# Attention values of two key/value heads per matmul in a fused decoder-layer step on eight cores

## The chip, the cores and the metric

One Trainium2 chip, all eight cores, each running the same program on its own share of the tokens. There is no exchange between the cores. The metric is the device time, in microseconds, of the slowest core. Each core has a matrix engine (TensorE, PE in the profile), VectorE (DVE), ScalarE (ACT), GpSimd (POOL) and a DMA-issuing SyncE (SP).

## The reference, cut to what matters

One decoder layer over 256 prompt tokens and 8 sequences of 4 sample tokens. A gated recurrence and a sliding-window attention run side by side on one normalised input projection; their outputs are concatenated, multiplied by `w_out`, and followed by a SwiGLU block. The part that is changed is the product of the attention probabilities with the values:

```python
p = sink_softmax(s, sink)                         # 16 query heads in 4 groups
o = jnp.einsum('bnhgqs,bnshd->bnqhgd', p, vb)     # h: 4 key/value heads, g: 4 query heads each, d: 64
...
xp = xp + jnp.concatenate([oa, ob], axis=-1) @ w_out[l]
```

Query head 4h+g reads the values of key/value head h. The 16 heads of 64 columns are rows 1024 to 2047 of `w_out`.

## The kernel before

Each core owns 40 tokens (32 of the prompt, 8 of the samples: two sequences of 4) and recomputes what it needs of the 128 tokens ahead of them. Nearly all of the work is one stream of 195 weight slabs of 128 x 2048 fp32 (1 MB). Slab i goes through these steps:

- SP loads it into `raw[i % 6]` (L326), after the sixth slab before it has been split (`low_done`).
- ACT copies it, rounded, to `wh` (L463, "high").
- DVE writes the remainder to `wl` (L742, "low").
- PE multiplies with `wh` and then with `wl`, in single-pass fp32r matmuls of 512 moving columns.

Around the slabs, each engine runs a list written out by hand: `before(i)` on PE, `at(i)` on ACT, DVE and POOL hold the small work that goes ahead of slab i on that engine, and each engine executes its list strictly in order. What crosses engines waits on semaphores. The stages are slabs 0 to 7 (forget gate), 8 to 11 (keys and values), 12 to 19 (attention queries), 20 to 27 (recurrence queries), 28 to 35 (gate), 36 to 43 (`S_I`: recurrence values, for two token tiles, so 16 high and 8 low matmuls a slab), 44 to 59 (`w_out`), then the SwiGLU block.

The work around the change, in the order of each engine:

- PE ahead of slab 32 turns the probabilities (L1232 to L1237); ACT ahead of slab 34 copies them to `probs_ta`, `probs_tb` and `s_probs_t` (L589 to L592).
- PE ahead of slab 34: `attention_values()`, which ends by raising `pv_done`; then `level_sums(2)` (L1184), then slab 34 (high L1113, low L1116). Ahead of slab 35: `level_sums(3)` and `level_turned(0)` (L1273). Ahead of slab 36: `level_sums(4)`, `level_turned(1)`, `level_products(0)` (L1282), then the wait for `att_done`, and the first slab of `S_I` (L1101 high, L1105 low), which takes banks 2 and 3.
- ACT ahead of slab 36: an exponential (L616) that needs `level_sums(2)`, the copy of the turned levels (L622) that needs `level_turned(0)`, the sigmoid of `silu(2, 0)` (L706, with its table load), then high(36). Ahead of slab 37: the copy of the attention output from PSUM bank 3 to `att` (L600), which waits for `pv_done` and raises `att_done`.
- DVE ahead of slab 34: the products of L916 to L920 and level 0 (L936, L937), then low(34). Ahead of slab 35: level 1, then a wait for `pv_done`, then `block_sum(4)` (L760), then low(35).
- POOL ahead of slab 32 waits for `pv_done` to clear `qt_s` (L420).

The attention values are plain fp32 matmuls, and each of them stands as two instructions in the profile. The 40 matmuls run over 4 key/value heads and 2 parities of the query head: stationary the 64 value columns of one head, moving the 64 (prompt) or 16 (samples) probability columns of two of the four query heads, so that `att` comes out with two heads of 64 rows in each 128-row chunk, in the order of `w_out`'s rows.

Of the kernel before, what the change touches and what calls it, by code (L numbers as in the profile page):

```python
# [29 lines left out]
ACT = mybir.ActivationFunctionType  # L30
# [3 lines left out]
P = 128  # L34
D = 2048
KD = D // P
SEQ, NB, LS = 256, 8, 4
OWN_P = SEQ // CORES
SB = 2
OWN = OWN_P + SB * LS  # L40
# [3 lines left out]
BH, KVH, G, HD = 16, 4, 4, 64  # L44
# [4 lines left out]
B_KEYS = WIN - A_PREV  # L49
# [13 lines left out]
SLAB = 2048  # L63
# [9 lines left out]
COLS = 8  # L73
# [100 lines left out]
def layer_kernel(nc, x_a, x_b, n_a, n_b, cache_k, cache_v, state_in, gains_d, heads_d, lower_d, sinks_d, table_d, weights,  # L174
# [5 lines left out]
    with ExitStack() as ctx:  # L180
        def sb(name, shape, dt=F32):
            return ctx.enter_context(nc.sbuf_tensor(name, shape, dt))
# [14 lines left out]
        kv_a = sb("kv_a", [P, 512])  # L197
        kv_b = sb("kv_b", [P, 512])
# [23 lines left out]
        bank = [ctx.enter_context(nc.psum_tensor(f"bank{i}", [P, 512], F32)) for i in range(8)]  # L222
# [29 lines left out]
        c_v = reg_s[:, 0, SB * 256:2 * SB * 256].rearrange("p (b c) -> p b c", b=SB)  # L252
# [4 lines left out]
        probs_ta = va[1][:, 0:512].rearrange("p (k r) -> p k r", k=KVH)  # L257
        probs_tb = va[1][:, 512:1024].rearrange("p (k r) -> p k r", k=KVH)
        kT = reg_s0[:, 0:2 * KEYS].rearrange("p (n s) -> p n s", n=2)
        s_kT = reg_s0[:, 2 * KEYS:2 * KEYS + 2 * S_KEYS].rearrange("p (n s) -> p n s", n=2)  # L260
        att = reg_s0[:, 0:8 * OWN].rearrange("p (c t) -> p c t", c=8)
        qT_p = ga[:, 8 * OWN:8 * OWN + 8 * OWN_P]
        qT_s = ga[:, 8 * OWN + 8 * OWN_P:16 * OWN]
        s_probs_t = ga[:, 16 * OWN:16 * OWN + 3 * P].rearrange("p (n r) -> p n r", n=3)
# [26 lines left out]
        s = {n: ctx.enter_context(nc.semaphore(n)) for n in names}  # L291
# [158 lines left out]
        def _(act):  # L450
# [38 lines left out]
            def at(i):  # L489
# [37 lines left out]
                if i == 19:  # L527

                    act.wait_ge(s["k_made"], 2)
                    for t in range(2):  # L530
                        act.wait_ge(s["cum_done"], t + 1)
                        for n in range(2):
                            ins = nc.scalar.activation(w_end[t][:, BLK * n:BLK * n + BLK], bank[4 + 2 * t + n][:, :], ACT.Exp)
# [11 lines left out]
                if i == 24:  # L545
                    act.wait_ge(s["eb_done"], 1)
                    act.wait_ge(s["kb_done"], 1)
                    for n in range(2):
                        ins = nc.scalar.activation(w_b[0:OWN, BLK * n:BLK * n + BLK], bank[6 + n][0:OWN, :], ACT.Exp)
# [14 lines left out]
                if i == 27:  # L564
# [4 lines left out]
                    for n in range(2):  # L569
                        ins = nc.scalar.activation(  # L570
                            qT_s[:, 32 * n:32 * n + 32].rearrange("p (b g l) -> p g b l", b=SB, g=G),
                            turned[:, G * n:G * n + G, OWN_P:OWN].rearrange("p g (b l) -> p g b l", b=SB), ACT.Copy)
# [24 lines left out]
                    silu(0, (i - 28) // 4, qa)  # L597
                if i == 37:
                    act.wait_ge(s["pv_done"], 1)
                    nc.scalar.activation(att, bank[3][:, 0:8 * OWN].rearrange("p (c t) -> p c t", c=8), ACT.Copy)\  # L600
                        .then_inc(s["att_done"], 1)
                if i in (41, 45):
                    j = (i - 41) // 4
                    act.wait_ge(s["used"], S_I + PER * (j + 1))
# [30 lines left out]
                if i == 48:  # L635
                    act.wait_ge(s["s0_done"], 1)
                    for n in range(2):
                        ins = nc.scalar.activation(reg_s0[:, BLK * n:BLK * n + BLK], bank[6 + n][:, :], ACT.Copy)
# [6 lines left out]
                if i == 50:  # L645
                    act.wait_ge(s["o_done"], 1)
                    for h in range(AH):
                        if h == 4:
                            act.wait_ge(s["od_done"], 1)
                        ins = nc.scalar.activation(w_b[0:OWN, P * h:P * h + P], bank[4 + h // 4][0:OWN, P * (h % 4):P * (h % 4) + P],  # L650
                                                   ACT.Square, accum_out=ors[0:OWN, h:h + 1])
# [31 lines left out]
                if i in GATE_AT:  # L683
                    c = GATE_AT.index(i)
                    low_part(6 + 2 * c, S_FFN + FFN_BLOCKS[c][0], 2 * c % 4)
                if i - 1 in GATE_AT:
                    c = GATE_AT.index(i - 1)
# [4 lines left out]
                if i in UP_AT:  # L692
                    c = UP_AT.index(i)
                    low_part(7 + 2 * c, S_FFN + FFN_BLOCKS[c][1], (2 * c + 1) % 4)
                c, j = divmod(i - S_FFN - 14, 8)
# [19 lines left out]
            for i in range(N_SLABS):  # L715
                if i:
                    at(i)
                    high(i)
                    if i < 4:
                        x_high(2 * i)  # L720
                        x_high(2 * i + 1)
                else:
                    x_high(0)
                    first_part(0)
                    x_high(1)
                    for k in range(1, PIECES):
                        first_part(k)
                if i in Y_ADD:
                    last_part(Y_ADD.index(i))
# [350 lines left out]
        def _(pe):  # L1080
            mm = nc.tensor.matmul
# [156 lines left out]

            def attention_values():
                pe.wait_ge(s["pt_copied"], 1)  # L1240
                out = bank[3][:, 0:8 * OWN].rearrange("p (c t) -> p c t", c=8)
                for k in range(KVH):
                    v = slice(256 + HD * k, 256 + HD * k + HD)
                    vc = slice(HD * k, HD * k + HD)
                    for par in range(2):
                        d = slice(HD * par, HD * par + HD)

                        def of(p):
                            return p.rearrange("p (m r t) -> p m r t", m=2, r=2)[:, :, par, :]

                        def of_s(p):
                            return p[:, 32 * k:32 * k + 32].rearrange("p (b m r l) -> p m r b l", b=SB, m=2, r=2)[:, :, par]

                        o = out[d, 2 * k:2 * k + 2, 0:OWN_P]
                        mm(o, kv_a[:, v], of(probs_ta[:, k, :]), start=True, stop=False)
                        mm(o, kv_b[0:B_KEYS, v], of(probs_tb[0:B_KEYS, k, :]), start=False, stop=True)
                        o = out[d, 2 * k:2 * k + 2, OWN_P:OWN].rearrange("p m (b l) -> p m b l", b=SB)
                        for b in range(SB):
                            mm(o, c_v[:, b, vc], of_s(s_probs_t[:, b, :]), start=(b == 0), stop=False)
                        ins = mm(o, kv_a[OWN_P:OWN, v], of_s(s_probs_t[OWN_P:OWN, SB, :]), start=False, stop=True)  # L1260
                ins.then_inc(s["pv_done"], 1)

            def level_turned(u):
# [93 lines left out]
            def before(i):  # L1357
# [17 lines left out]
                if i == 34:  # L1375
                    attention_values()
# [23 lines left out]
            for i in range(N_SLABS):  # L1400
# [46 lines left out]
                elif i < S_DN:  # L1447
                    c, up = divmod((i - S_FFN) // PER, 2)
# [21 lines left out]
def weight_slabs(w_in, w_out, w_gate, w_up, w_down):  # L1470

    def column_block(w, c0):
        return w[:, c0:c0 + BLK].reshape(PER, 4, P, BLK).transpose(0, 2, 1, 3).reshape(PER, P, SLAB)

    def by_columns(rows):

        return rows.reshape(2, 4, P, D // BLK, BLK).transpose(3, 0, 2, 1, 4).reshape(COLS, P, SLAB)

    out = [column_block(w_in, c0) for c0 in W_IN_ORDER]
    out += [w_out[COLS * P:].reshape(-1, P, SLAB), by_columns(w_out[:COLS * P])]  # L1480
    for c in range(NC):
        pair = [column_block(w_gate, BLK * c), column_block(w_up, BLK * c)]
        out += pair if c else [pair[up][q:q + 1] for up, q in FIRST_PAIR]
    out += [w_down[:-COLS * P].reshape(-1, P, SLAB), by_columns(w_down[-COLS * P:])]
    return np.ascontiguousarray(np.concatenate(out))
# [68 lines left out]
```

## Time and profile before

| | |
|---|---|
| median of 3 runs | 732.54 us (732.13 to 735.19) |
| the profiled execution | 731.86 us |
| its slowest core, number 4, first to last instruction | 730.0 us |
| spans of the eight cores | 723.1 to 730.0 us |
| PE, DVE, ACT busy on core 4 | 570.8, 567.4, 470.4 us |

All rows below are of core 4, the slowest. Times are counted from the first instruction of that core. PE busy time is the matmuls, PEld the loads of the stationary operand. "[3.85 <-issue]" behind a row is the idle time of that engine just before it, and what ended it; "PEclk" is the granted TensorE clock as a share of full speed (0.5 is 1.2 GHz, 1.0 is 2.4 GHz).

### The profile page before, as it was taken

Reading aid. Unit: us, or ns where it says so; the run is one execution under the profiler, and the core shown is the slowest. Engines: PE = TensorE matmul, PEld = TensorE weight load, DVE = VectorE, ACT = ScalarE, POOL = GpSimd, SP = SyncE. Lnnn points to the kernel's source line nnn. Section 1 sums busy time; section 2 is a strip of 40 time slices with the busy share of each in tenths; the row PEclk is TensorE's granted clock in tenths of the full one; section 3 lists DMA queues with packets and bytes.
Section 4 is the critical chain, followed back from the end, with each engine's and each line's share of the span. In section 5 each row is a group of like instructions: output and inputs, shape, how many; then the busy total and the mean of one; then the engine's idle time right before and its main releaser. Section 6 shows DMA issues by size and latency. Waiting matters only on the chain.

```text
span 730.0 us, 6618 instructions; the slowest of 8 cores (723.1 to 730.0 us)
## 1 busy us (share of the span) xinstructions
PE 570.8 (78%) x2411; PEld 371.4 (51%) x2411; DVE 567.4 (78%) x448; ACT 470.4 (64%) x407; POOL 17.9 (2%) x32
## 2 busy tenths in 40 slices
PE   4959986898999996886978776677777758666775
PEld 3737654565677764543655443344434435343433
DVE  3625897968577776898998978888888878777777
ACT  4357785859355367688765656777666766666664
POOL 1201000000000010000000000000000000000000
PEclk9979998779799999799998989999999989999999
DMA  8998878888453698999999999999999999999993
GB/s 212 295 332 269 264 249 298 273 260 285 132 173 116 178 290 251 284 317 343 343 331 323 325 328 331 345 348 341 331 331 344 344 349 335 325 350 345 342 331 119
DMA packets 34360, 213.23 MB, mean 292 GB/s; under 512 B 5741, under 2 KB 6445, under 8 KB 9832
## 3 DMA queue, kind: packets, MB, share of 16 engines
q1 hardware_dynamic: 32744, 207.59, 86.3%
q0 software_dynamic: 1584, 5.23, 2.8%
q8 instruction: 19, 0.31, 0.2%
q14 instruction: 13, 0.11, 0.1%
HBM read 210.79 MB, written 2.90 MB: 293 GB/s over the span
## 4 chain that ended last, share of the span: by engine, by line
DMA 37%; PE 26%; DVE 20%; ACT 8%; issue 6%; SPq 2%; DVEq 0%; ACTq 0%
DMA raw<-in_weights 37%; DVE wl L742 15%; PE bank L1101 7%; ACT wh L463 7%; PE bank L1105 3%; PE bank L1116 3%; PE bank L1113 2%; PE bank L1139 1%; PE bank L1127 1%; PE bank L1164 1%; PE bank L1136 1%; DVE reg_s L1008 1%; PE bank L1273 1%; PE bank L1124 1%; SPq L320 1%
## 5 line engine op out<-in xcount | busy, mean ns | idle before, releaser
L742 DVE TENSOR_TENSOR wl<-raw,wh 128x2048 fp32r<-128x2048 f32 x192 | 438.0, 2288 | 115.4 <-ACT wh L463 90.4
L463 ACT ACTIVATE wh<-raw 128x2048 fp32r<-128x2048 f32 x191 | 362.9, 1910 | 155.4 <-DMA raw<-in_weights 134.2
L1116 PE MATMUL bank<-wl,own_s 128*104 128x512 f32 x448 | 138.6, 434 | 77.2 <-DVE wl L742 77.0
L1116 PEld LDWEIGHTS bank<-wl,own_s 128*104 128x104 f32 x448 | 74.3, 181 | 136.6 <-DVE wl L742 116.3
L1113 PE MATMUL bank<-wh,own_s 128*104 128x512 f32 x448 | 135.6, 428 | 8.1 <-ACT wh L463 8.0
L1101 PE MATMUL bank<-wh,reg_x 128*128 128x512 f32 (+1 forms) x320 | 85.1, 422 | 20.9 <-ACT wh L456 9.3
L1113 PEld LDWEIGHTS bank<-wh,own_s 128*104 128x104 f32 x448 | 77.9, 181 | 42.7 <-ACT wh L463 8.9
L1101 PEld LDWEIGHTS bank<-wh,reg_x 128*128 128x128 f32 (+1 forms) x320 | 61.4, 196 | 39.3 <-ACT wh L456 9.3
L1127 PE MATMUL bank<-wl,reg_x 128*104 128x512 f32 x144 | 42.6, 419 | 27.4 <-DVE wl L742 27.4
L1127 PEld LDWEIGHTS bank<-wl,reg_x 128*104 128x104 f32 x144 | 22.4, 172 | 46.9 <-DVE wl L742 41.3
L1124 PE MATMUL bank<-wh,reg_x 128*104 128x512 f32 x144 | 41.4, 411 | 5.5 <-DVE ga L760 5.4
L1105 PE MATMUL bank<-wl,reg_x 128*128 128x512 f32 (+1 forms) x160 | 39.7, 390 | 0.0
L1124 PEld LDWEIGHTS bank<-wh,reg_x 128*104 128x104 f32 x144 | 24.2, 174 | 17.4 <-DVE ga L760 5.8
L1105 PEld LDWEIGHTS bank<-wl,reg_x 128*128 128x128 f32 (+1 forms) x160 | 28.9, 181 | 7.6
L476 ACT ACTIVATE parts<-bank 40x512 f32<-40x512 f32 x28 | 16.5, 589 | 9.1 <-PE bank L1116 8.8
L622 ACT ACTIVATE lv_t<-bank 128x320 f32<-128x320 f32 x10 | 4.3, 433 | 26.1 <-PE bank L1273 26.1
L936 DVE TENSOR_TENSOR reg_h<-qa,qb 40x512 f32<-40x512 f32 x10 | 6.8, 681 | 10.9 <-PE bank L1273 9.6
L1139 PE MATMUL bank<-wl,reg_x 128*104 128x512 f32 x32 | 9.4, 415 | 7.0 <-DVE wl L742 7.0
L1136 PE MATMUL bank<-wh,own_s 128*104 128x512 f32 x32 | 11.3, 486 | 3.6 <-DVE own_s L992 3.6
L1139 PE MATMUL bank<-wl,own_s 128*104 128x512 f32 x32 | 10.6, 461 | 2.4 <-DVE wl L742 2.4
L760 DVE TENSOR_TENSOR ga<-bank,parts 40x512 f32<-40x512 f32 x13 | 8.8, 677 | 3.9 <-issue 3.9
L616 ACT ACTIVATE qb<-bank 40x512 f32<-40x512 f32 x10 | 5.9, 587 | 7.8 <-PE bank L1184 7.7
(280 smaller groups left out, 437.4 us busy)
## 6 DMA issues: line engine op xcount, KB each, us to landing
raw<-in_weights SPq DMA_DIRECT2D x191, 1024.0 KB, 13.9
reg_h<-in_x_a SPq DMA_DIRECT2D x4, 256.0 KB, 9.3
raw<-in_weights SPq DMA_DIRECT2D x4, 256.0 KB, 7.5
reg_h<-in_x_b SPq DMA_DIRECT2D x4, 256.0 KB, 9.8
reg_s<-in_state_in POOLq DMA_DIRECT2D x2, 512.0 KB, 8.1
sample_state<-reg_s POOLq DMA_DIRECT2D x2, 512.0 KB, 10.7
const<-in_c_all SPq DMA_DIRECT2D x1, 769.0 KB, 19.2
qa<-in_n_a SPq DMA_DIRECT2D x1, 512.0 KB, 21.0
```

Of the source, the lines that this page charges most:

```text
L463: nc.scalar.activation(wh[:, i % WH, :], raw[:, i % RAW, :], ACT.Copy).then_inc(high_done, 1)
L476: nc.scalar.activation(parts[0:OWN, n % 2, :], bank[b][LOW:STAT, :], ACT.Copy).then_inc(s["lo_done"], 1)
L742: tt(wl[:, i % WL, :], raw[:, i % RAW, :], wh[:, i % WH, :].bitcast(F32), ALU.subtract).then_inc(low_done, 1)
L760: ins = tt(to, bank[b][0:OWN, :], parts[0:OWN, n % 2, :], ALU.add)
L1101: mm(out[t], x[t][:, 4 * q + k, rows[t]], hi[:, k, :], start=(q == 0 and k == 0 and x is xh), stop=False)
L1105: ins = mm(out[t], xh[t][:, 4 * q + k, rows[t]], lo[:, k, :], start=False, stop=(q == 3 and k == 3))
L1113: mm(bank[b][0:STAT, :], own_s[:, slot[4 * q + k], :], hi[:, k, :], start=(q == 0 and k == 0), stop=False)
L1116: ins = mm(bank[b][0:STAT, :], own_s[:, slot[4 * q + k], :], lo[:, k, :], start=False, stop=(q == 3 and k == 3))
L1124: mm(bank[n][0:STAT, :], stat, hi[:, n, :], start=first, stop=False)
L1127: ins = mm(bank[n][0:STAT, :], stat, lo[:, n, :], start=False, stop=False)
L1136: mm(bank[n][0:STAT, :], stat[:, 4 * half + k, :], hi[:, k, :], start=False, stop=False)
L1139: ins = mm(bank[n][0:STAT, :], stat[:, 4 * half + k, :], lo[:, k, :], start=False, stop=(half == 1 and k == 3))
```

## The change

The values of two neighbouring key/value heads (2m and 2m+1) become one stationary operand of 128 columns, and all probability columns of both heads are moved against it: 2 x 128 for the prompt, 64 for the samples. The output of head pair m goes to bank 2+m. Only half of it is meant: rows 0 to 63 with the columns of head 2m, rows 64 to 127 with those of head 2m+1. Ten matmuls stand for 40. ACT then picks the wanted quarters with eight copies in place of one. In `att`, a chunk now holds one query head of head 2m above the same query head of head 2m+1, and the host permutes the rows of `w_out` to match.

```diff
@@ ACT, ahead of slab 37
                     act.wait_ge(s["pv_done"], 1)
-                    nc.scalar.activation(att, bank[3][:, 0:8 * OWN].rearrange("p (c t) -> p c t", c=8), ACT.Copy)\
-                        .then_inc(s["att_done"], 1)
+                    for m in range(2):
+                        for r in range(2):
+                            rows = slice(HD * r, HD * r + HD)
+                            chunk = att[rows, 4 * m:4 * m + 4, :]
+                            nc.scalar.activation(chunk[:, :, 0:OWN_P],
+                                                 bank[2 + m][rows, P * r:P * r + P].rearrange("p (g t) -> p g t", g=G), ACT.Copy)
+                            ins = nc.scalar.activation(
+                                chunk[:, :, OWN_P:OWN].rearrange("p g (b l) -> p g b l", b=SB),
+                                bank[2 + m][rows, 2 * P + 32 * r:2 * P + 32 * r + 32]
+                                .rearrange("p (b g l) -> p g b l", b=SB, g=G), ACT.Copy)
+                    ins.then_inc(s["att_done"], 1)
@@ PE, attention_values()
                 pe.wait_ge(s["pt_copied"], 1)
-                out = bank[3][:, 0:8 * OWN].rearrange("p (c t) -> p c t", c=8)
-                for k in range(KVH):
-                    ...
-                    for par in range(2):
-                        ...
-                        mm(o, kv_a[:, v], of(probs_ta[:, k, :]), start=True, stop=False)
-                        mm(o, kv_b[0:B_KEYS, v], of(probs_tb[0:B_KEYS, k, :]), start=False, stop=True)
-                        ...
-                        for b in range(SB):
-                            mm(o, c_v[:, b, vc], of_s(s_probs_t[:, b, :]), start=(b == 0), stop=False)
-                        ins = mm(o, kv_a[OWN_P:OWN, v], of_s(s_probs_t[OWN_P:OWN, SB, :]), start=False, stop=True)
+                for m in range(2):
+                    v = slice(256 + P * m, 256 + P * m + P)
+                    vc = slice(P * m, P * m + P)
+
+                    o = bank[2 + m][:, 0:2 * P].rearrange("p (k r) -> p k r", k=2)
+                    mm(o, kv_a[:, v], probs_ta[:, 2 * m:2 * m + 2, :], start=True, stop=False)
+                    mm(o, kv_b[0:B_KEYS, v], probs_tb[0:B_KEYS, 2 * m:2 * m + 2, :], start=False, stop=True)
+                    o = bank[2 + m][:, 2 * P:2 * P + 64]
+                    r = slice(64 * m, 64 * m + 64)
+                    for b in range(SB):
+                        mm(o, c_v[:, b, vc], s_probs_t[:, b, r], start=(b == 0), stop=False)
+                    ins = mm(o, kv_a[OWN_P:OWN, v], s_probs_t[OWN_P:OWN, SB, r], start=False, stop=True)
                 ins.then_inc(s["pv_done"], 1)
@@ host, weight_slabs()
-    out += [w_out[COLS * P:].reshape(-1, P, SLAB), by_columns(w_out[:COLS * P])]
+    heads_paired = w_out[COLS * P:].reshape(2, 2, G, HD, D).transpose(0, 2, 1, 3, 4)
+    out += [heads_paired.reshape(-1, P, SLAB), by_columns(w_out[:COLS * P])]
```

## Rows read from the trace of the kernel before

**Rows 1.** The page: the DMA slices, and the shares of the chain that ended last.
```profile
DMA  8998878888453698999999999999999999999993
...
DMA 37%; PE 26%; DVE 20%; ACT 8%; issue 6%; SPq 2%; DVEq 0%; ACTq 0%
```

**Rows 2.** Chain that ended last, 140 to 260 us: start, length, what.
```profile
177.94 1.18 PE bank L1116 x4
...
194.80 0.03 ACT lv_t L622
...
198.98 0.42 ACT reg_s L600
...
199.44 5.53 PE bank L1101 x16
...
208.72 3.86 PE bank L1101 x16
212.57 1.81 PE bank L1105 x8
...
256.69 1.92 ACT wh L463
```

**Rows 3.** Groups by line, 179.0 to 189.9 us: two of four groups of matmuls.
```profile
L1259 PE MATMUL bank<-ga,reg_s 128*64 128x16 f32 x32 | 4.0, 244 | 0.0
...
L1260 PE MATMUL bank<-ga,kv_a 8*64 8x16 f32 x16 | 2.7, 244 | 0.0
```

**Rows 4.** PE in order of time, 158 to 208 us: start, length, line.
```profile
165.52 1.08 PE L1113 MATMUL bank<-wh,own_s 128*104 128x512 f32 x4
...
189.82 0.65 PE L1184 MATMUL bank<-own_lf,sums 128*40 128x512 f32 x1
190.27 1.91 PE L1113 MATMUL bank<-wh,own_s 128*104 128x512 f32 x4
...
199.44 5.53 PE L1101 MATMUL bank<-wh,reg_x 128*128 128x512 f32 x16 [1.38 <-ACT reg_s L600]
```

**Rows 5.** Stretches of one us: busy PE, PEld, DVE, ACT, POOL; PEclk; DMA.
```profile
183.00:184.00 1.00, 1.00 (x10) 0.76 (x9) 1.00 (x1) 0.00 (x0) 0.00 (x0) 0.79 0.34 131
...
193.00:194.00 1.00, 1.00 (x4) 0.30 (x2) 0.00 (x0) 0.00 (x0) 0.00 (x0) 0.59 0.06 8
...
200.00:201.00 1.00, 1.00 (x5) 0.81 (x4) 1.00 (x1) 0.99 (x2) 0.00 (x0) 0.82 0.03 8
```

**Rows 6.** DVE and ACT in order of time, 177 to 200 us.
```profile
182.65 2.27 DVE L742 TENSOR_TENSOR wl<-raw,wh 128x2048 fp32r<-128x2048 f32 x1
...
189.99 0.68 DVE L760 TENSOR_TENSOR ga<-bank,parts 40x512 f32<-40x512 f32 x1 [3.85 <-issue]
190.51 0.59 ACT L616 ACTIVATE qb<-bank 40x512 f32<-40x512 f32 x1 [7.73 <-PE bank L1184]
```

**Rows 7.** Chain, other stretches: the nearest matmuls to those that are added.
```profile
104.65 7.14 PE bank L1164 x16
...
154.98 2.29 PE bank L1212 x16
...
262.20 3.57 PE bank L1302 x32
```

**Rows 8.** ACT in order of time, 207 to 222 us: small copies from PSUM.
```profile
215.27 0.44 ACT L622 ACTIVATE lv_t<-bank 128x320 f32<-128x320 f32 x1 [4.09 <-PE bank L1273]
215.61 0.28 ACT L630 ACTIVATE kv_b<-bank 128x32 f32<-128x32 f32 x2
215.76 0.46 ACT L631 ACTIVATE qt_t<-bank 128x320 f32<-128x320 f32 x1
```

**Rows 9.** Stretches of ten us (columns as in rows 5), and what SP waited for.
```profile
260.00:270.00 10.00, 9.31 (x61) 7.29 (x60) 8.12 (x8) 6.39 (x6) 0.26 (x1) 1.00 0.99 278
...
280.00:290.00 10.00, 5.71 (x26) 2.95 (x24) 9.48 (x6) 9.55 (x8) 0.00 (x0) 0.97 0.68 200
...
SPq L326 <- DVE wl L742: 601.4, 180, 14.4
```

More of the change, by code:

```diff
@@ L1240, in attention_values @@
                 pe.wait_ge(s["pt_copied"], 1)
-                out = bank[3][:, 0:8 * OWN].rearrange("p (c t) -> p c t", c=8)
-                for k in range(KVH):
-                    v = slice(256 + HD * k, 256 + HD * k + HD)
-                    vc = slice(HD * k, HD * k + HD)
-                    for par in range(2):
[L1246 to L1254, printed above, removed]
-                        mm(o, kv_a[:, v], of(probs_ta[:, k, :]), start=True, stop=False)
-                        mm(o, kv_b[0:B_KEYS, v], of(probs_tb[0:B_KEYS, k, :]), start=False, stop=True)
-                        o = out[d, 2 * k:2 * k + 2, OWN_P:OWN].rearrange("p m (b l) -> p m b l", b=SB)
-                        for b in range(SB):
-                            mm(o, c_v[:, b, vc], of_s(s_probs_t[:, b, :]), start=(b == 0), stop=False)
-                        ins = mm(o, kv_a[OWN_P:OWN, v], of_s(s_probs_t[OWN_P:OWN, SB, :]), start=False, stop=True)
+                for m in range(2):
[9 more added lines that the diff above has]
+                    ins = mm(o, kv_a[OWN_P:OWN, v], s_probs_t[OWN_P:OWN, SB, r], start=False, stop=True)
                 ins.then_inc(s["pv_done"], 1)
```

## The prediction

> **What bounds the kernel now.** I read the views from wide to narrow. The page comes first. Its chain that ended last is 37% DMA and 26% PE, and its DMA slices show nearly full transfers from about 260 us to the end, with a hole of 4 to 6 tenths at 180 to 260 us [rows 1]. So the kernel has a long tail bound by transfers, and a middle in which something else holds the transfers back. SP's own waits say what: the loads waited 601.4 us in all for DVE's low part, that is for a free `raw` buffer, and not for anything else of weight [rows 9]. A load starts when compute frees its buffer. If compute gets through the middle earlier, the saturated tail starts earlier and ends earlier by as much.
>
> Next, the chain in the stretch around the change. The reader is to see that it never leaves PE from 177.94 to 194.77 us, then goes over ACT (L622 at 194.80, L600 at 198.98), and is back on PE from 199.44 to 256.3 us [rows 2]. The attention values lie in the first part. They begin when the low matmuls of slab 33 have let them through, at 179.06, and end at 189.89, where the following L1184 takes over in the chain; its record starts at 189.82 [rows 4]. That is 10.83 us for 80 instructions: four groups, of 32, 16, 16 and 16, with no idle time inside (the first and the last of them stand in [rows 3]). They are small: 16 or 64 moving columns. The clock matters too: it drops from 1.0 to 0.5 during 183 to 184 us and comes back only in 193 to 194 us [rows 5], so the second half of the attention values and slab 34 ran at 1.2 GHz. Four matmuls of 512 columns took 1.91 us there, against 1.08 us at full clock [rows 4].
>
> Last, who waited. DVE sat idle 3.85 us before L760; the row says "issue", but the code has a wait for `pv_done` there. ACT sat idle 7.73 us before L616, which needs the L1184 behind the attention values [rows 6].
>
> **What goes.** The 80 instructions, 10.83 us on PE, all of them on the chain.
>
> **What comes on PE.** Ten matmuls, 20 instructions: 8 with 256 moving columns and 12 with 64, all with 128 stationary columns. The trace has plain fp32 instructions with 128 stationary columns: 512 moving columns took 7.14/16 = 0.446 us each, 128 took 3.57/32 = 0.112 us each, and 3 moving columns, where only the load of the stationary side is left, took 2.29/16 = 0.143 us each, partly at the low clock [rows 7]. I take half of 0.446 for 256 columns and 0.112 for 64, as the load side, not the moving side, is the floor: 8 x 0.22 + 12 x 0.112 = 3.1 us. Below, nothing excludes half the small ones: 8 x 0.22 + 12 x 0.056 = 2.4 us. Above, with loads that do not overlap the stream (0.143 us more for each): 3.1 + 20 x 0.143 = 6.0 us. At the low clock, 8 x 0.43 + 12 x 0.22 = 6.1 us.
>
> The wider stationary side is the point against this change. The Trainium skill, "TensorE: Matmul & The Clock Gate", section "LDWEIGHTS (loading the stationary operand)", says that the load takes time by the number of columns, whatever the depth: 107 ns for 128 columns, 53 ns for 64. This case's 0.143 us with 3 moving columns agrees with it in kind. Laid end to end with the streams, that gives an estimate of 4.5 us in place of my 3.1. By it the slack of the next paragraph shrinks from 1.5 to 0.1 us, which is the reason to name unoverlapped loads among what could make the forecast wrong.
>
> **Which wait ends last then.** With 3.1 us, PE is through at 182.2. L1184 (0.3) and the four high matmuls of slab 34 (3.86/16 = 0.24 each at full clock [rows 2], so 0.95) end at 183.4. The low matmuls need low(34), which DVE runs from 182.65 to 184.92 [rows 6], whatever PE does. So PE waits 1.5 us, and any price of the attention values up to 4.6 us costs nothing at all. From 184.96: low 1.15, L1184 0.26, `level_turned(0)` 0.6, so 187.0. ACT has long finished L616. From L622 to L600 it took 198.98 - 194.80 = 4.18 us [rows 2] (the table load, the sigmoid, high(36)), all of it ACT's own work that was not waiting: L600's place is reached at 187.0 + 4.18 = 191.2. The sigmoid needs `block_sum(4)`; DVE, no longer held by `pv_done`, begins it where its idle time began (189.99 - 3.85 = 186.1 [rows 6]) and is through at 186.8, in time.
>
> **What comes on ACT.** Eight copies in place of one of 0.42 us. Two copies of 32 columns passed in 0.15 us (215.61 to 215.76), one of 320 columns in 0.34 (215.27 to 215.61) [rows 8]. So 32 columns cost 0.075 each, and 128 columns, on the line between the two, 0.165: 4 x 0.075 + 4 x 0.165 = 0.96, and 0.1 until the last is written: 1.05 us, 0.65 more than now. Below: no dearer than the 0.42. Above: eight times a whole one, 8 x 0.34 = 2.7 us. The row of 32 columns is of the same kind as the new copies, so I take 1.05. They lie on the path. Behind them in ACT's queue stands L616 of the next level, which PE needs only two slabs later.
>
> So `att_done` comes at 192.25, where it came at 199.40. Is PE there? DVE's low(35) now runs 186.8 to 189.1, slab 35's low matmuls end at 190.3, then L1184, `level_turned(1)` and `level_products(0)`, 1.3 us: 191.6. PE waits 0.6 us for ACT, as it waited 1.38 before [rows 4]. **The first slab of `S_I` starts at 192.3 in place of 199.44: 7.2 us earlier.**
>
> **What the clock adds.** That first slab took 5.53 us for its 16 high matmuls, the next one 3.86 [rows 2]: 1.7 us of low clock right behind the thin stretch of small matmuls and waiting. The new stretch is denser on PE, with shorter waits than the 1.38 before, so the low part may vanish (8.9 us saved in all) or come again (7.2). The Trainium skill, same page, section "What's actually happening", has it that activity of the engine releases the clock; by that the denser stretch would keep it, the saving would be the 8.9, and the time 723.6 us. The trace agrees only in part, since the clock fell at 183 to 184 us with PE busy all the time, in small matmuls [rows 5]. Both ends seem equally likely to me, and I take the middle, 8.0 us.
>
> **The rest.** The copy of the banks adds no wait: bank 2 is unused between the copies of the probabilities and `S_I`, and that stage already waits for `att_done`. The permuted rows of `w_out` are the same bytes. POOL's clearing of `qt_s` follows `pv_done` earlier and is needed only in slab 39. One load moves at once: that behind low(35), 3.9 us earlier, into a time when the transfers are idle. From 192.3 on PE is the bound for eight slabs as before; ACT has idle time there (4.09 us before one L622 [rows 8]), and so have the transfers [rows 1]. At 256.7 the chain passes over ACT and DVE, which move along. At 260 to 270 us the transfers fill up (0.99), and at 280 to 290 they drop to 0.68 once more [rows 9], which shows that compute still decides their start there. So the 8.0 us should arrive at the end: 731.86 - 8.0 = 723.9 for an execution like the profiled one. The median of the runs is 0.7 above that one: **724.5 us**.
>
> **Rivals.**
> - *The low clock covers the attention values and slabs 34 and 35.* It did so over half of them now, so it can. Attention 6.1 us, to 185.2; L1184 0.6, high and low 1.7 each (the 1.91 group [rows 4]), then 0.3 and 0.9, from 189.2: 190.4; plus 4.18 and 1.05: 195.7. Saved 3.7 us, or 5.4 if the first slab of `S_I` gets its full clock: 727 to 729 us.
> - *The transfers swallow it.* If the tail's start is set by bandwidth and not by buffers, an earlier middle only makes the buffers full sooner. For it: 37% of the chain is DMA, and 0.99 at 260 us. Against it: the hole at 180 to 260 and the 0.68 at 280. Price: 6 us or more of the saving lost, 731 to 732.5 us.
> - *More than the sum.* Later stretches also have their low clock and their hole at 280 us; if the shift frees one such stretch of about 2 us, 722 down to 720.5 us.
> - *Slower: the low clock lands in `S_I`.* There PE is the bound with no slack. A slab has 24 matmuls of 512 columns, 5.7 us at full clock, 10.2 at the low one: 4.6 us each. Two whole slabs eat up the saving; with three (13.8 - 8.9 = 4.9 us) the time is 737 us. For it: the clock did fall early in this stage, at 200 to 201 us [rows 5]. Against it: the one low stretch around the attention values lasted 10 us, and the later slabs of the stage each took 3.9 and 1.8 us, the full clock [rows 2].
> - *A change of price of the eight copies* is a bound and not a case: at 2.7 us it costs 1.7 us.
>
> **Chances.** Forecast (saved 7.2 to 8.9) 0.60, of it 0.30 for a first slab at full clock and 0.30 for one partly at the low clock; low clock 0.14, swallowed 0.10, more 0.11, slower 0.05. About 0.5%, 3.7 us, is what a measurement of this kernel can tell from no change. Faster takes the forecast, "more" and most of "low clock" (0.84); same takes the swallowed case and the edge of "low clock" (0.11). The range goes from 720.5 to 729.5: it leaves out the swallowed and the slower case. The forecast's own is 722.8 to 726 (sum 8.9 at one end, dear copies and a low first slab at the other).
>
> **What would show it.** In the profile after: 20 attention instructions in 2.4 to 4.5 us; PE idle about 1.5 us before L1116 of slab 34, on L742; no idle before L760; L616 early; eight ACT copies within about 1.1 us; the first L1101 of `S_I` near 192.3; the last of that stage 7 to 9 us earlier than 256. The forecast is wrong if the clock falls inside the dense part, if the attention instructions do not overlap their loads and take over 4.6 us, or if the DMA share at 270 to 290 us shows a longer hole, with the end unmoved.

## The result

| | before | changed |
|---|---|---|
| median | 732.72 us (8 runs) | 726.75 us (8 runs) |
| the profiled execution | 731.86 us | 726.73 us |
| spans of the cores | 723.1 to 730.0 us | 714.2 to 725.0 us |

The ratio is 0.9916, with the interval 0.9888 to 0.9944: 6.0 us saved, with 4.1 to 8.2 inside the interval. In some executions the cores of one die, sometimes of both, show a lower granted clock than the others and take longer; the ratios leave out the slowest of these, and cores without such a drop are called undisturbed below.

The page of the changed kernel, beside [rows 1], shows the same picture: a hole in the transfers in the middle, full transfers behind it.

```profile
DMA  8997969897534597899999999999999999999993
...
DMA 38%; PE 25%; DVE 20%; ACT 9%; issue 6%; SPq 2%; DVEq 0%; ACTq 0%
```

The slowest core is now number 1, so absolute times are of another core; I count from its first L1255, at 178.88 us (179.06 before). The chain that ended last, in parts from 177 us on (start, length, what; the lines of [rows 2] under their new numbers: L622 is L631, L600 is L604 and L606, L1101 is L1110):

```profile
177.86 1.18 PE bank L1125 x4
179.04 0.43 PE bank L1255 x2
179.47 0.63 PE bank L1256 x2
180.10 0.59 PE bank L1260 x4
180.69 0.36 PE bank L1261 x2
...
183.63 1.71 PE bank L1122 x4
185.33 1.69 PE bank L1125 x4
...
187.91 0.03 ACT lv_t L631
...
188.37 1.28 ACT L715
...
192.18 0.16 ACT reg_s L604
...
193.58 5.52 PE bank L1110 x16
...
202.82 3.85 PE bank L1110 x16
...
249.80 0.63 PE bank L1274 x8
```

The reader is to see four things. The attention values take from 178.88 to 183.18, where L1193 starts: 4.30 us for 20 instructions, in place of 10.8. The two groups of slab 34 behind them take 1.71 and 1.69 us, the low clock. And the eight copies from 192.1 to 193.58 hold the first matmul of `S_I`, which starts 14.70 us behind the first L1255; it was 20.38 on core 4 before. The same count on all cores is 20.28 to 20.42 before, and 14.65 to 14.70 after on six cores, 13.66 and 13.77 on the two others. In the mean of eight cores that is 20.36 and 14.45: 5.9 us less, about the 6.0 us of the total. Last, the stage `S_I` ends on PE at 250.4, 71.55 us behind the first L1255; on core 4 before it was 256.3, 77.27 us behind.

The two other cores are numbers 2 and 3. There slab 34 ran at the full clock, and PE waited for DVE's low part and then for the copies:

```profile
181.20 1.18 PE L1125 MATMUL bank<-wl,own_s 128*104 128x512 f32 x4 [0.37 <-DVE wl L751]
...
188.94 3.96 PE L1110 MATMUL bank<-wh,reg_x 128*128 128x512 f32 x16 [1.15 <-ACT reg_s L606]
```

By group, 178.8 to 183.3 us (beside [rows 3]):

```profile
L1256 PE MATMUL bank<-reg_h,kv_b 40*128 40x256 f32 x4 | 1.4, 428 | 0.0
L1260 PE MATMUL bank<-ga,reg_s 128*128 128x64 f32 x8 | 1.3, 287 | 0.0
L1255 PE MATMUL bank<-reg_h,kv_a 128*128 128x256 f32 x4 | 1.3, 404 | 0.0
L1261 PE MATMUL bank<-ga,kv_a 8*128 8x64 f32 x4 | 0.9, 294 | 0.0
```

The stretches of one us answer to [rows 5]. The clock still falls, now behind the attention values, and again with the first slab of `S_I`:

```profile
183.00:184.00 1.00, 1.00 (x5) 0.73 (x5) 1.00 (x1) 0.34 (x1) 0.20 (x1) 0.73 0.18 74
185.00:186.00 1.00, 1.00 (x4) 0.73 (x4) 1.00 (x3) 0.00 (x0) 0.00 (x0) 0.50 0.00 0
...
193.00:194.00 1.00, 0.42 (x1) 0.41 (x2) 1.00 (x1) 0.97 (x5) 0.00 (x0) 0.85 1.10 467
```

DVE and then ACT in order of time (beside [rows 6]). L769 follows L946 at once: the 3.85 us of waiting are gone. L625 waits 0.98 us where it waited 7.73:

```profile
185.37 0.68 DVE L946 TENSOR_TENSOR reg_s<-reg_h,qb 40x512 f32<-40x512 f32 x1
185.98 0.68 DVE L769 TENSOR_TENSOR ga<-bank,parts 40x512 f32<-40x512 f32 x1
186.69 2.29 DVE L751 TENSOR_TENSOR wl<-raw,wh 128x2048 fp32r<-128x2048 f32 x1
...
183.66 0.59 ACT L625 ACTIVATE qb<-bank 40x512 f32<-40x512 f32 x1 [0.98 <-PE bank L1193]
...
192.09 0.25 ACT L604 ACTIVATE reg_s<-bank 64x128 f32<-64x128 f32 x1
...
192.25 0.18 ACT L606 ACTIVATE reg_s<-bank 64x32 f32<-64x32 f32 x1
192.44 0.27 ACT L604 ACTIVATE reg_s<-bank 64x128 f32<-64x128 f32 x1
```

A copy of 64 x 128 is followed after 0.16 to 0.18 us, and one of 64 x 32 after 0.19 to 0.20, no cheaper than the large one.

The transfers fill up one stretch of ten us earlier than in [rows 9], and their hole moves from 280 to 270 us:

```profile
250.00:260.00 10.00, 9.30 (x73) 7.49 (x72) 8.25 (x10) 6.38 (x6) 3.35 (x4) 1.00 0.94 252
260.00:270.00 10.00, 10.00 (x75) 5.61 (x73) 5.63 (x3) 4.60 (x4) 0.00 (x0) 1.00 1.02 339
270.00:280.00 10.00, 8.54 (x42) 5.46 (x42) 6.88 (x7) 9.33 (x23) 0.00 (x0) 0.95 0.60 195
```

### The profile page after: what moved, and what is told of

It reads as the page before. It is cut to its first block, busy times and chain, and to the rows that moved or that the text cites. A ratio compares the mean times of both kernels' runs of the same rounds, so it can differ in the third digit from the quotient of the medians.

```text
span 725.0 us, 6505 instructions; the slowest of 8 cores (714.2 to 725.0 us)
## 1 busy us (share of the span) xinstructions
PE 563.5 (78%) x2351; PEld 362.8 (50%) x2351; DVE 567.1 (78%) x448; ACT 471.0 (65%) x414; POOL 18.1 (3%) x32
## 4 chain that ended last, share of the span: by engine, by line
DMA 38%; PE 25%; DVE 20%; ACT 9%; issue 6%; SPq 2%; DVEq 0%; ACTq 0%
DMA raw<-in_weights 38%; DVE wl L751 16%; PE bank L1110 7%; ACT wh L463 7%; PE bank L1125 3%; PE bank L1114 3%; PE bank L1122 2%; PE bank L1173 1%; PE bank L1136 1%; PE bank L1148 1%; PE bank L1274 1%; SPq L345 1%; SPq L320 1%; PE bank L1133 1%; PE bank L1338 1%
## 5 line engine op out<-in xcount | busy, mean ns | idle before, releaser
L1125 PE MATMUL bank<-wl,own_s 128*104 128x512 f32 x448 | 136.9, 429 | 75.6 <-DVE wl L751 74.9
L1122 PE MATMUL bank<-wh,own_s 128*104 128x512 f32 x448 | 133.5, 422 | 9.7 <-ACT wh L463 9.6
L1125 PEld LDWEIGHTS bank<-wl,own_s 128*104 128x104 f32 x448 | 72.7, 178 | 135.3 <-DVE wl L751 116.0
L1110 PE MATMUL bank<-wh,reg_x 128*128 128x512 f32 (+1 forms) x320 | 84.7, 420 | 21.9 <-ACT wh L456 9.8
L1122 PEld LDWEIGHTS bank<-wh,own_s 128*104 128x104 f32 x448 | 76.4, 178 | 45.1 <-ACT wh L463 11.6
L1110 PEld LDWEIGHTS bank<-wh,reg_x 128*128 128x128 f32 (+1 forms) x320 | 61.2, 195 | 40.1 <-ACT wh L456 9.8
L1136 PEld LDWEIGHTS bank<-wl,reg_x 128*104 128x104 f32 x144 | 22.1, 171 | 46.5 <-DVE wl L751 41.1
L631 ACT ACTIVATE lv_t<-bank 128x320 f32<-128x320 f32 x10 | 4.3, 434 | 26.0 <-PE bank L1274 26.0
L1148 PE MATMUL bank<-wl,own_s 128*104 128x512 f32 x32 | 10.6, 461 | 4.2 <-DVE wl L751 4.2
L1145 PE MATMUL bank<-wh,own_s 128*104 128x512 f32 x32 | 10.4, 453 | 2.9 <-DVE own_s L1001 2.9
L1136 PE MATMUL bank<-wl,own_s 128*104 128x512 f32 x32 | 9.7, 428 | 1.8 <-DVE wl L751 1.8
L1148 PEld LDWEIGHTS bank<-wl,reg_x 128*104 128x104 f32 x32 | 4.7, 168 | 12.3 <-DVE wl L751 11.2
## 6 DMA issues: line engine op xcount, KB each, us to landing
reg_h<-in_x_b SPq DMA_DIRECT2D x4, 256.0 KB, 10.3
```

What stands on the lines that cost most here:

```text
L1110: mm(out[t], x[t][:, 4 * q + k, rows[t]], hi[:, k, :], start=(q == 0 and k == 0 and x is xh), stop=False)
L1122: mm(bank[b][0:STAT, :], own_s[:, slot[4 * q + k], :], hi[:, k, :], start=(q == 0 and k == 0), stop=False)
L1125: ins = mm(bank[b][0:STAT, :], own_s[:, slot[4 * q + k], :], lo[:, k, :], start=False, stop=(q == 3 and k == 3))
L1136: ins = mm(bank[n][0:STAT, :], stat, lo[:, n, :], start=False, stop=False)
L1145: mm(bank[n][0:STAT, :], stat[:, 4 * half + k, :], hi[:, k, :], start=False, stop=False)
L1148: ins = mm(bank[n][0:STAT, :], stat[:, 4 * half + k, :], lo[:, k, :], start=False, stop=(half == 1 and k == 3))
```

## The experiments

Two measures stand in the table: the length of the attention step on PE, and the time from its first matmul to the first matmul of `S_I`. Both are of cores 0 to 3, which were undisturbed in all of the profiled executions. The ratio is to the kernel before on the same chip.

| kernel | attention, us | to `S_I`, us | ratio (95% interval) |
|---|---|---|---|
| before | 10.3 to 11.1 | 20.28 to 20.42 | |
| changed | 4.30 | 14.70 (two cores), 13.77, 13.66 | 0.9916 (0.9888 to 0.9944) |
| e1_copies_alone | 10.2 to 11.0 | 21.33 to 21.44 | 1.0029 (0.9983 to 1.0076) |
| e2_one_copy | 4.30 | 13.65 to 13.68 (three), 12.71 | 0.9849 (0.9789 to 0.9909) |
| e3_copies_early | 4.30 to 4.55 | 13.41 to 13.44 | 0.9871 (0.9828 to 0.9914) |
| e4_copies_sigmoid | 4.30 | 12.53 to 12.56 (three), 12.25 | 0.9851 (0.9791 to 0.9910) |
| e5_by_depth | 3.63 | 13.75 to 13.76 | one execution |
| e6_narrow_moving | 5.13 (two), 5.55 (two) | 13.97 (two), 16.74 (two) | one execution |
| e7_before_twice | 24.2 to 24.5 | 33.76 to 33.84 | 1.0223 (1.0144 to 1.0302) |
| e8_half_values | 2.10 | 14.64 to 15.21 | 0.9936 (0.9865 to 1.0007) |
| e9_all_three | 3.63 | 12.52 to 12.55 (three), 15.21 | 0.9890 (0.9807 to 0.9972) |
| e10_changed_again | 4.30 | 14.66 to 14.70 (three), 13.76 | 0.9931 (0.9891 to 0.9972) |

**Does the place count one for one?** The kernel before with the attention values run twice:

```diff
+                for again in range(2):
                     for k in range(KVH):
                         ...
```

> The kernel before with the attention values computed twice over: 160 instructions in place of 80, 10.8 us or more of added PE time. Theory (what is lost or won there arrives at the end one for one, since the transfers wait for buffers in the middle): the total rises by 10.5 to 11.5 us, to 743 to 744 us. Rival (the tail of transfers swallows part): a rise of 5 us or less.

`S_I` starts 13.4 us later, as the added half ran at the low clock throughout. The total rises by 2.23%, 16 us of some 733 (10.5 to 22). Undisturbed cores alone (0 to 3, in two of the executions) took 742.6 and 740.9 us in the mean, against 726.4 for those of the kernel before on that chip: 14.5 to 16 us more. More arrives at the end than my number said, because more was added, and nothing is swallowed: from the start of `S_I` to the end it took 528.3 us in the mean of eight cores, against 528.4 for the kernel before. The rival with the transfers falls.

**The copies.** The kernel before with eight copies, and the changed one with a single copy:

```diff
# e1, on the kernel before
-                    nc.scalar.activation(att, bank[3][:, 0:8 * OWN]..., ACT.Copy)
+                    for m in range(2):
+                        for r in range(2):
+                            ...
+                            nc.scalar.activation(chunk[:, :, 0:OWN_P], src[:, :, 0:OWN_P], ACT.Copy)
+                            ins = nc.scalar.activation(chunk[:, :, OWN_P:OWN], src[:, :, OWN_P:OWN], ACT.Copy)
# e2, on the changed kernel
-                    (the eight copies)
+                    nc.scalar.activation(att, bank[2][:, 0:8 * OWN]..., ACT.Copy)
```

> The kernel before with its 40 matmuls, but att written by eight ACT copies (four of 64 x 128, four of 64 x 32) in place of one. Measure: from the first L1255 to the first matmul of stage S_I, 20.4 us before (mean of eight cores) and 14.6 after the change. Theory (the copies lie on the path and cost 1.45 us, as seen after): 20.4 + 1.05 = 21.4 us, total about 733.8 us. Rival (the path behind the copies has slack, their price is hidden): 20.4 us and no change in total.

> The changed kernel with its ten matmuls, but one ACT copy of 128 x 320 from bank 2 in place of the eight; the picking of the wanted quarters is left out, so att holds other numbers. Theory: the copies fall from 1.45 to 0.4 us and S_I starts 1.0 us earlier, 13.5 us behind the first L1255; total about 725.7. Rival (PE itself, or the DVE's low part, is the last to arrive): 14.5 us and 726.7.

Both say the same: 1.0 us on the path, in full. The 21.4 is what the theory said. The 13.65 and the 12.71 are each 1.0 below what the changed kernel took on cores with the same clock over slab 34 (14.70, and 13.66 to 13.77); the expected 13.5 was taken from the mean of all cores. In the total, e1 can't be told from no change (1.0 us is below what the interval resolves), and e2 shows more than the 1.0 us. Some of that is the first slab of `S_I`: its high matmuls took 3.76 to 3.80 us on these four cores, not the 5.36 of core 1.

That the single copy brings the clock back was not shown by itself, but the traces of all runs agree with it. On 17 undisturbed cores (in the changed kernel, e1, e6 and e10) PE waited 2.0 to 2.4 us for the copies, and on all 17 the first slab of `S_I` was partly at 0.5. On 37 cores PE waited 1.1 us or less, and on 35 of them that slab had the full clock; on the two others the clock had not come back since slab 34. With waits between these, as the 1.38 of the kernel before, both occur. So dear copies may have cost twice: on the path, and by the wait that they gave PE.

**The slack in front of low(34).** Half of the attention values left out:

```diff
-                for m in range(2):
+                for m in range(1):
```

> The changed kernel with the second head pair's five matmuls left out, so half of att holds other numbers: PE gets through 2.15 us earlier. Theory of the recorded prediction (PE then waits for low(34), a slack of 1.5 us at full clock): nothing is gained from the shorter work itself; only if the clock stays at its full level over slab 34 does S_I start earlier, by up to 1.2 us: 13.4 to 14.6 us behind the first L1255. Rival (the slack is not there, PE's time counts in full): 12.4 us. Total 724.5 to 726.7.

`S_I` starts no earlier: 14.64 to 15.21 us with 2.10 us of attention, against 14.70 with 4.30. PE in order of time on core 1 shows where the 2.2 us went, into the wait for low(34); and the low group of slab 34 and the high group of slab 35 behind it ran at the low clock, 2.03 us in place of 1.18. That low clock is why these cores lie above the 14.6 us that I had as the latest, three of them by 0.5:

```profile
180.28 1.10 PE L1122 MATMUL bank<-wh,own_s 128*104 128x512 f32 x4
183.87 2.03 PE L1125 MATMUL bank<-wl,own_s 128*104 128x512 f32 x4 [2.49 <-DVE wl L751]
...
187.26 2.03 PE L1122 MATMUL bank<-wh,own_s 128*104 128x512 f32 x4
```

In its total the run saved no more than the changed kernel: undisturbed cores took 720.2 us in the mean against 726.4 for the kernel before on that chip, 6.2 us less, and 717.5 against 723.6 in e10_changed_again, 6.1 less.

**What a matmul of the new kind costs.** The order of the ten changed, and the prompt part in matmuls of 128 moving columns:

```diff
# e5: kv_a for both pairs, kv_b for both, the cached keys, then the 8 own keys
+                for m in range(2):
+                    mm(prompt(m), kv_a[...], probs_ta[:, 2 * m:2 * m + 2, :], start=True, stop=False)
+                for m in range(2):
+                    mm(prompt(m), kv_b[0:B_KEYS, ...], probs_tb[...], start=False, stop=True)
+                for b in range(SB):
+                    for m in range(2):
+                        mm(sample(m), c_v[:, b, ...], s_probs_t[:, b, ...], start=(b == 0), stop=False)
+                for m in range(2):
+                    mm(sample(m), kv_a[OWN_P:OWN, ...], s_probs_t[OWN_P:OWN, SB, ...], start=False, stop=True)
# e6: in the order of the changed kernel
+                    for k in range(2):
+                        mm(o[:, k, :], kv_a[:, v], probs_ta[:, 2 * m + k, :], start=True, stop=False)
+                        mm(o[:, k, :], kv_b[0:B_KEYS, v], probs_tb[0:B_KEYS, 2 * m + k, :], start=False, stop=True)
```

> The changed kernel with the ten matmuls in another order: first the two of 128 keys, then the two of 40, then the four of the cached keys, then the two of 8, so that the depth of the stationary operand changes 3 times and not 7. After the change they took 4.30 us, about 0.31 us for 256 moving columns and 0.15 for 64, 0.1 more each than the stream. Theory A (each change of depth holds back the next load): about 3.7 us. Theory B (each load of 128 columns is exposed whatever its neighbours are): 4.3 us.

> The changed kernel with the prompt part as eight matmuls of 128 moving columns in place of four of 256: the same columns, eight more loads of 128. Theory B (a load of 128 columns costs 0.1 us beside its stream): 4.30 + 8 x 0.1 = 5.1 us. Theory C (the extra 0.1 us belongs to the stream of 256 columns, not to the load; the 128 x 128 matmuls at L1302 took 0.112 us each): 4.3 us or less.

Theory A holds to 0.07 us: 3.63 us on all six undisturbed cores. PE in order of time, e5_by_depth, core 0:

```profile
176.73 1.02 PE L1257 MATMUL bank<-reg_h,kv_a 128*128 128x256 f32 x4
177.69 1.13 PE L1259 MATMUL bank<-reg_h,kv_b 40*128 40x256 f32 x4
178.75 1.10 PE L1263 MATMUL bank<-ga,reg_s 128*128 128x64 f32 x8
179.78 0.65 PE L1266 MATMUL bank<-ga,kv_a 8*128 8x64 f32 x4
180.36 0.43 PE L1193 MATMUL bank<-own_lf,sums 128*40 128x512 f32 x1
```

From the first line to L1193 that is 3.63 us. The chain, which counts from the end of one piece to the end of the next, tells the plain price from that of a change of depth. In e5_by_depth, core 1:

```profile
178.97 0.86 PE bank L1257 x4
179.83 1.06 PE bank L1259 x4
180.89 1.03 PE bank L1263 x8
```

L1257 follows matmuls of depth 128 and has that depth itself: 0.86/4 = 0.215 us for 256 moving columns, the 0.22 that I had used. L1259, with the same columns, comes behind a change and takes 0.20 more. For 64 columns, eight instructions here and four at L1260 of the changed kernel differ by 1.03 - 0.59 = 0.44, so 0.11 each, and again the 0.112 that I had used. The changed kernel shows the same in one line: L1255 took 0.43 us behind slab 33 (depth 128) and 0.63 behind L1261 (depth 8). So a load of 128 columns hides behind its neighbours as long as the depth of the stationary operand stays the same. The plain prices add up to 8 x 0.215 + 12 x 0.11 = 3.04 us. Over it, 8 changes cost 1.26 us in the changed kernel and 4 cost 0.59 here, and the four that e5 does without were worth (4.30 - 3.63)/4 = 0.17 us each. (The 8 own keys also start at partition 32, so for them a change of depth is a change of place as well.) The Trainium skill, "TensorEngine Tiling (Array Packing)", section "Tiling Modes", says that a switch of the tiling mode drains the engine; that fits, if the depths of 128, 40 and 8 run in different modes, which no row shows.

Theory B's number came true as well, 5.13 us, but e6 adds four changes of depth along with its eight loads, so 4 x 0.17 = 0.7 of its 0.83 us are already accounted for. By changes alone, its 12 cost (5.13 - 3.04)/12 = 0.17 us each, which leaves nothing for the loads. PE in order of time, e6_narrow_moving, core 0, with the depth changing at each line:

```profile
175.07 0.38 PE L1256 MATMUL bank<-reg_h,kv_a 128*128 128x128 f32 x2
175.39 0.48 PE L1257 MATMUL bank<-reg_h,kv_b 40*128 40x128 f32 x2
175.80 0.49 PE L1256 MATMUL bank<-reg_h,kv_a 128*128 128x128 f32 x2
176.22 0.48 PE L1257 MATMUL bank<-reg_h,kv_b 40*128 40x128 f32 x2
```

Of the 6.5 us that PE saved, the changes of depth, 8 in place of 32, are only a part. The chain of the kernel before, core 4, ten instructions at full clock:

```profile
180.19 0.26 PE bank L1255 x2
180.45 0.25 PE bank L1256 x2
180.70 0.34 PE bank L1259 x4
181.04 0.21 PE bank L1260 x2
```

They sum to 1.06 us, so all 80 would have taken 8.5 at full clock, and 2.3 of the 10.8 us were the low clock. L1259 and L1260 differ by two instructions and 0.13 us, which leaves 0.08 for a change there, and at most 0.13 at L1255. An estimate from these rows is 32 x 0.08 to 0.13 = 2.6 to 4.2 us of changes before, against 1.3 after.

**Taking the copies and the sigmoid off the path.**

```diff
# e3: the block of the eight copies
-                if i == 37:
+                if i == 36:
# e4: as e3, and
-                if i in (36, 40):
-                    silu(2, (i - 36) // 4, ga)
+                if i in (37, 40):
+                    silu(2, (i - 37) // 3, ga)
```

> The changed kernel with the eight copies moved from ahead of slab 37 to ahead of slab 36 in ACT's list, where ACT sat idle 3.65 us after the change. Theory: att_done comes some 7 us earlier and leaves the path; S_I then waits for high(36) alone, which ends 0.1 us before the copies begin now: 14.6 - 1.4 = 13.2 us behind the first L1255; total about 725.3. Rival (moving them delays the exponential of level 2, and PE with it): 14.5 us or more.

> As e3_copies_early, and the sigmoid of silu(2, 0) with its table load (1.9 us of ACT) moved behind high(36) to ahead of slab 37. Theory: high(36) ends 1.9 us earlier, and PE's own level_products(0) becomes the last to arrive, 12.6 us behind the first L1255, 2.0 us less than after the change; total about 724.7. Rival (low(36) or the level of DVE arrives last, or the sigmoid is late for silu on DVE and holds low(37)): 13.2 us or more, or PE stalls at the second slab of S_I, and 725.5 or more.

> The changed kernel with all three: copies moved, sigmoid moved (as e4_copies_sigmoid), and the matmuls in order of depth (as e5_by_depth). The attention matmuls should take 3.63 us, and the clock should no longer fall over slab 34. Theory (in e4 PE's chain over low(34) and low(35) is the last to arrive, so a shorter attention step gains only what the clock costs on slab 34): 12.2 to 12.5 us from the first L1255 or its successor to S_I, no more than 0.3 us better than e4. Rival (PE's time counts in full): 11.8 us. Total beside the kernel before: ratio 0.985.

> The changed kernel once more, unaltered, on the chip of e9_all_three, for a comparison of the two on one chip: 14.6 us from the first L1255 to S_I, ratio to the kernel before 0.992 as at first; so e9 should be 2.2 us or 0.3% faster than it, or 3.8 us where the low clock of the first slab of S_I is gone too.

e3 gives 13.41 to 13.44 us, 0.2 more than expected, e4 12.25 to 12.56, as expected. Both totals came out lower than expected (720 us, not 725), with the first slab of `S_I` at full clock on all eight cores of each. ACT in order of time, e4_copies_sigmoid, core 0: the copies now fill ACT's idle time, and high(36) follows L631 at once.

```profile
183.96 0.27 ACT L604 ACTIVATE reg_s<-bank 64x128 f32<-64x128 f32 x1 [0.59 <-PE bank L1261]
...
188.59 0.44 ACT L631 ACTIVATE lv_t<-bank 128x320 f32<-128x320 f32 x1 [2.56 <-PE bank L1274]
188.92 1.91 ACT L463 ACTIVATE wh<-raw 128x2048 fp32r<-128x2048 f32 x1
```

PE no longer waits at `S_I`, and the high matmuls of its first slab took 3.76 to 3.78 us there on all four cores. e9 adds the order by depth to e4 and gains nothing further (12.52 to 12.55). PE in order of time, e9_all_three, core 0, shows why: it waits for DVE's low part in slab 34 and in slab 35.

```profile
182.39 1.18 PE L1125 MATMUL bank<-wl,own_s 128*104 128x512 f32 x4 [1.04 <-DVE wl L751]
...
186.53 1.18 PE L1125 MATMUL bank<-wl,own_s 128*104 128x512 f32 x4 [1.00 <-DVE wl L751]
```

On the fourth of its cores the clock fell at the end of the attention step and stayed low, and `S_I` started 2.7 us later than on the others: the order by depth does not keep the clock up for certain. It was expected not to fall there at all.

Medians of the runs that enter the ratios: e3 720.4 and e4 719.8 us against 729.8 for the kernel before on its chip, e9 719.8 against 729.2, the changed kernel 723.7 against 729.2 on that same chip (e10). The intervals of the ratios overlap with the changed kernel's. The spans of undisturbed cores, in the mean over the executions, resolve more (standard errors 0.3 to 0.5 us):

| chip | before | the others |
|---|---|---|
| of e1 to e4 | 723.2 | e1 725.1, e2 714.8, e3 715.1, e4 714.8 |
| of e9 and e10 | 723.6 | e10 (the changed kernel) 717.5, e9 714.8 |

So e9 is 2.7 us faster than the changed kernel on one chip, inside the 2.2 to 3.8 expected. e1 is 1.9 us longer than the kernel before, so its copies show here too. e3 and e4 save 8.1 and 8.4 us where the changed kernel saved 6.1 on its chip. Which of the three is best, these numbers don't say.

## Why the prediction came out as it did

The time, 726.75 us, lies inside the range and 2.25 us above the forecast: 8.0 us were to be saved, 6.0 were. It is 0.75 above the forecast's own band of 722.8 to 726, just below the low-clock rival's 727 to 729; the range held because it took in that rival. By the total alone the 8.0 is not refuted, since 4.1 to 8.2 fit the interval. It is the traces that show what was missed.

- **The path.** PE over the attention values, ACT from the level copy to `att_done`, PE again: right in its order, on all cores. So was the share of each waiting engine: DVE no longer waits before `block_sum(4)`, ACT hardly before the exponential. From the level copy to the first att copy I had 4.18 us, and it took 192.18 - 187.91 = 4.27.
- **The attention step** was mis-sized: 3.1 us forecast, 4.30 measured. The two prices, 0.22 and 0.112 us, were right (0.215 and 0.11). I took them from L1302 and L1164, whose instructions follow each other at one depth; here the depth changed eight times, at about 0.16 us each, and the sum had no term for that. The end-to-end estimate by the load rule of the Trainium skill ("TensorE: Matmul & The Clock Gate", "LDWEIGHTS (loading the stationary operand)"), 4.5 us, came nearer, though e5 shows that it is not the loads as such that are exposed. On the path the miss cost nothing: cores 2 and 3 of the changed kernel, with 4.30 us at full clock, reach `S_I` after 13.77 and 13.66 us, and e5, with 3.63 us, after 13.75. It may have cost through the clock, as the bullet after next shows.
- **The slack before low(34)** was right: 4.30 us is within the 4.6 that I had called free, cores 2 and 3 still waited 0.37 and 0.27 us there, e5 about 1.04, and halving the work (e8) brought nothing. The wait of 1.5 us that I had as a sign was seen on no core, as the 3.1 us had not come true.
- **The clock over slab 34** is the larger missed term. I had counted it at full speed in the forecast and only the first slab of `S_I` as open. On six of eight cores it fell between 181 and 185 us, and on these `S_I` starts 0.9 to 1.0 us later than on the two others. It was half of my low-clock rival: low over slab 34, not over the attention values. The order of the matmuls seems to bear on it. With the ten in the order of the change, the clock was low over slab 34 on 26 of 36 undisturbed cores (the changed kernel, e2, e3, e4, e10); with the same ten by depth it was low on 1 of 12 (e5, e9).
- **The copies** were mis-sized: 1.05 us forecast, 1.4 to 1.5 measured. Two copies of 128 x 32 at 0.075 us each had been the nearest row; a 64 x 32 copy between two larger ones cost 0.19 to 0.20.
- **The start of `S_I`**: forecast 13.2 us behind the first L1255. With the 0.4 of the copies it is 13.7 (cores 2 and 3), with about 1.0 of the clock 14.7 (the six others).
- **The first slab of `S_I`**: I took half of the 1.7 us, on the ground that PE would wait 0.6 us there in place of 1.38. PE was through with its own work after 12.6 us, as I had it, but the copies came later: it waited 2.1 us on the six cores and 1.15 on the two others. The six had the low clock in that slab, so in the mean it came to nothing (4.94 us for the high matmuls, 4.97 before).
- **The rest**: right, one for one. `S_I` to the end took 528.3 us in the mean of the cores and 528.4 before, and e7 agrees in the other direction.

So of the 8.0 us, 7.2 rested on the start of `S_I` and 0.8 on the clock in its first slab. The first came to 5.9 (0.4 lost to copies, about 0.8 in the mean to the clock over slab 34), the second to zero.

## What to carry to other kernels

When small work sits on the chain, list what each engine must have before the next large stage can start, with its own end time; the gain stops at the second-latest, here DVE's low part ahead of the copies on ACT, whatever the removed work was worth. A change that moves work to another engine should also place it: the same eight copies cost 1.0 us where they were put and nothing one slab earlier, in a hole that the change itself had opened. And price a new matmul by a row whose neighbours are alike as well as its shape, and keep matmuls of one depth together where the chain runs over them.

## What the runs showed of the hardware

- Plain fp32 instructions with 128 stationary columns took 0.215 us each (256 moving columns) or 0.11 (64) in runs of one depth (e5_by_depth); a change of depth between 128, 40 and 8 added 0.15 to 0.20 us. With 64 stationary columns it was about 0.08 to 0.13 (the kernel before).
- A copy of 64 x 32 from PSUM in a chain of copies cost 0.19 to 0.20 us on ACT, one of 64 x 128 cost 0.16 to 0.18.
- The granted clock fell from 1.0 to 0.5 within or behind the attention step on all eight cores before and on six of eight after, with PE shown as busy all the time. In e5_by_depth, with the same work in 3.63 us, it stayed at 1.0 over slabs 34 and 35 on all six undisturbed cores; in e9_all_three it fell on one of six. What decides it stays open.
- The first slab of `S_I` was partly at 0.5 on all 17 undisturbed cores where PE had waited 2.0 to 2.4 us before it, and at 1.0 on 35 of 37 where it had waited 1.1 us or less.
